# A recurrence's level products two slots later, and the weight cuts moved behind them

**Profiler page.** The page is one execution under the profiler, slowest core; times in us unless marked ns, Lnnn a source line. Parts: engine busy times, 40 slices in busy tenths (PEclk is TensorE's granted clock), DMA queues, the critical chain, the costliest instruction groups (busy, mean ns, idle before and its releaser), DMA issues.

```text
span 1191.3 us, 19612 instructions; the slowest of 8 cores (1178.7 to 1191.3 us)
## 1 busy us (share of the span) xinstructions
PE 1047.9 (88%) x8242; PEld 781.5 (66%) x8242; DVE 797.2 (67%) x1076; ACT 620.9 (52%) x714; POOL 63.6 (5%) x137
## 2 busy tenths in 40 slices
PE   4999999999899999999999999997767767777787
PEld 3867766778667787667877677765544545445475
DVE  4678643567434675346754399898778777777777
ACT  5554233532335433343423485876666666666675
POOL 0101001101011110110100100000000000000000
PEclk8899899999899999998999998999999999999989
DMA  8433542234422244222351899999999999999994
GB/s 248 137 124 102 124 143 79 72 90 107 134 73 62 88 137 121 88 58 94 93 148 55 276 329 344 340 337 347 337 336 345 339 338 342 342 334 344 339 336 153
DMA packets 71393, 245.24 MB, mean 206 GB/s; under 512 B 31589, under 2 KB 33509, under 8 KB 49541
## 3 DMA queue, kind: packets, MB, share of 16 engines
q1 hardware_dynamic: 58506, 243.20, 62.7%
q10 hardware_dynamic: 12800, 0.79, 0.7%
HBM read 240.75 MB, written 3.21 MB: 205 GB/s over the span
## 4 chain that ended last, share of the span: by engine, by line
DMA 33%; PE 32%; DVE 22%; ACT 7%; issue 3%; ACTq 1%; SPq 1%; POOL 0%; DVEq 0%
DMA raw_ring<-w_up 10%; PE bank L405 7%; PE bank L402 7%; PE bank L454 6%; DMA raw_ring<-w_down 6%; DMA raw_ring<-w_gate 6%; PE bank L406 5%; DVE w_lo L1454 5%; DMA raw<-w_mix 3%; DVE last_lo L1454 2%; DVE w_lo_more L1454 2%; DMA raw_ring<-ple_gate 2%; DVE w_lo L397 2%; ACT w_hi L1450 2%; DMA block_t<-keys_scratch 1%
## 5 line engine op out<-in xcount | busy, mean ns | idle before, releaser
L402 PE MATMUL bank<-in_hl,w_hi 128*128 128x512 f32 x544 | 243.7, 448 | 31.3 <-DVE in_hl L2068 15.5
L405 PE MATMUL bank<-in_hl,w_hi 128*128 128x512 f32 x544 | 232.2, 427 | 0.0
L406 PE MATMUL bank<-in_hl,w_lo 128*128 128x512 f32 x544 | 219.3, 403 | 0.0
L1454 DVE TENSOR_TENSOR w_lo<-raw_ring,w_hi 128x2048 fp32r<-128x2048 f32 x73 | 167.1, 2289 | 32.5 <-ACT w_hi L1450 32.4
L1450 ACT ACTIVATE w_hi<-raw_ring 128x2048 fp32r<-128x2048 f32 x73 | 139.4, 1910 | 52.4 <-DMA raw_ring<-w_down 19.0
L402 PEld LDWEIGHTS bank<-in_hl,w_hi 128*128 128x128 f32 x544 | 105.4, 194 | 82.8 <-issue 13.5
L405 PEld LDWEIGHTS bank<-in_hl,w_hi 128*128 128x128 f32 x544 | 105.5, 194 | 30.7 <-issue 7.0
L1470 PE MATMUL bank<-w_hi,hn_hl 128*128 128x512 f32 x208 | 89.4, 430 | 35.6 <-DVE w_lo L1454 35.2
L406 PEld LDWEIGHTS bank<-in_hl,w_lo 128*128 128x128 f32 x544 | 105.2, 193 | 20.1
L391 ACT ACTIVATE w_hi<-raw 128x1024 fp32r<-128x1024 f32 x70 | 73.5, 1052 | 79.3 <-DMA raw<-w_mix 77.7
L397 DVE TENSOR_TENSOR w_lo<-raw,w_hi 128x1024 fp32r<-128x1024 f32 x70 | 92.4, 1327 | 29.4 <-ACT w_hi L391 28.9
(11 more groups left out here) (278 smaller groups left out, 1875.7 us busy)
## 6 DMA issues: line engine op xcount, KB each, us to landing
raw<-w_mix SPq DMA_DIRECT2D x104, 512.0 KB, 4.3
raw_ring<-w_down SPq DMA_DIRECT2D x40, 1024.0 KB, 23.5
raw_ring<-w_gate SPq DMA_DIRECT2D x39, 1024.0 KB, 23.4
raw_ring<-w_up SPq DMA_DIRECT2D x38, 1024.0 KB, 23.3
raw_ring<-w_out SPq DMA_DIRECT2D x15, 1024.0 KB, 9.1
raw_ring<-ple_gate SPq DMA_DIRECT2D x14, 1024.0 KB, 23.8
raw<-w_up SPq DMA_DIRECT2D x6, 1024.0 KB, 23.1
raw<-w_gate SPq DMA_DIRECT2D x5, 1024.0 KB, 24.0
```

The costliest lines, as they stand in the source:

```text
L402: nc.tensor.matmul(out, w_h, x_hi, start=start, stop=False, skip_group_check=True)
L405: nc.tensor.matmul(out, w_h, x_lo, start=False, stop=False, skip_group_check=True)
L406: return nc.tensor.matmul(out, w_l, x_hi, start=False, stop=stop, skip_group_check=True)
L1454: nc.vector.tensor_tensor(lo_slot(n), raw_slot(n), hi_slot(n).bitcast(F32), ALU.subtract).then_inc(lo_ready, 1)
```

**Starting point.**

| | us |
|---|---|
| median of 3 runs (1186.5 to 1187.51) | 1186.54 |
| the profiled execution's own time | 1193.08 |
| its span, slowest core (all cores 1178.7 to 1191.3) | 1191.3 |
| TensorE matmul busy | 1047.9 (88%) |
| VectorE busy | 797.2 (67%) |
| ScalarE busy | 620.9 (52%) |
| GpSimd busy | 63.6 (5%) |

**Task.**

```python
u = rmsnorm(h, attn_norm_g) @ w_in                # RWKV and attention share one projection
...
def step(state, inp):                             # rwkv7_scan, one token
    r_t, w_t, k_t, v_t, kk_t, a_t = inp
    sa = einsum('bhvk,bhk->bhv', state, -kk_t)
    state = (state * w_t[:, :, None, :]
             + sa[..., None] * (kk_t * a_t)[:, :, None, :]
             + v_t[..., None] * k_t[:, :, None, :])
    y_t = einsum('bhvk,bhk->bhv', state, r_t)
    return state, y_t
...
h = h + concat([y_rwkv, y_fox]) @ w_out
h = h + (silu(hn @ w_gate) * (hn @ w_up)) @ w_down
h = h + sigmoid(rmsnorm(h) @ ple_gate_w + b) * e
```

**Modification.** The level products move from slots 45, 48, 51, 54 to 47, 50, 53, 56. Of the recurrence, the steps in slots 57, 58 and 72 go, and 67, 71 and 75 (in slab Q1) come. The fetch of V is issued ahead of the load of slab 10 instead of behind it. The roundings and subtractions of slabs 10 to 13 stand later; those of the other slabs are where they were.

```diff
-round_at = lambda s: (2, 9) if s in (2, 5) else (12, 14) if s == 8 else (0, 8)
-subtract_at = lambda s: (10, 13) if s in (2, 5) else (13, 15) if s == 8 else (3, 10)
+def cut_steps(usual, *special):
+    steps = {(s, kt): (s + 2, half) for s in range(12) for half, kt in enumerate(usual)}
+    moved = [(slab, half) for slab, half, _, _ in special]
+    steps = {at: piece for at, piece in steps.items() if piece not in moved}
+    steps.update({(s, kt): (slab, half) for slab, half, s, kt in special})
+    return steps
+
+ROUND_STEPS = cut_steps((0, 8), (4, 0, 2, 2), (4, 1, 2, 9), (7, 0, 5, 2), (7, 1, 5, 9),
+                        (10, 0, 9, 0), (10, 1, 9, 3), (11, 0, 9, 13), (11, 1, 10, 2),
+                        (12, 0, 10, 10), (12, 1, 11, 1), (13, 0, 11, 6), (13, 1, 11, 11))
+SUBTRACT_STEPS = cut_steps((3, 10), (4, 0, 2, 10), (4, 1, 2, 13), (7, 0, 5, 10), (7, 1, 5, 13),
+                           (10, 0, 9, 6), (10, 1, 9, 10), (11, 0, 9, 14), (11, 1, 10, 4),
+                           (12, 0, 10, 12), (12, 1, 11, 3), (13, 0, 11, 8), (13, 1, 11, 13))
...
-X_SLOTS, D_SLOTS = (45, 51), (48, 54)
-CHAIN_SLOTS = [*range(57, 64), 72, *range(80, 96)]
+X_SLOTS, D_SLOTS = (47, 53), (50, 56)
+CHAIN_SLOTS = [*range(59, 64), 67, 71, 75, *range(80, 96)]
...
                     if s == 7:
                         store_solved(g)
                         fetch_T(g)
+                        fetch_V(g)
                     if slab_of(g, s) + 3 < IN_SLABS:
                         load_slab(sp, slab_of(g, s) + 3, between=(lambda: take_blocks(g)) if s == 6 else None)
                     elif s == 6:
                         take_blocks(g)
-                    if s == 7:
-                        fetch_V(g)
...
-                        if kt in round_at(s) and slab_of(g, s) + 2 < IN_SLABS:
-                            round_slab(act, slab_of(g, s) + 2, halves=(round_at(s).index(kt),))
+                        slab, half = ROUND_STEPS.get((s, kt), (IN_SLABS, 0))
+                        if slab_of(g, slab) < IN_SLABS:
+                            round_slab(act, slab_of(g, slab), halves=(half,))
...
-                if kt in subtract_at(s) and slab_of(g, s) + 2 < IN_SLABS:
-                    subtract_slab(dve, slab_of(g, s) + 2, halves=(subtract_at(s).index(kt),))
+                slab, half = SUBTRACT_STEPS.get((s, kt), (IN_SLABS, 0))
+                if slab_of(g, slab) < IN_SLABS:
+                    subtract_slab(dve, slab_of(g, slab), halves=(half,))
```

**Forecast.** The prediction took TensorE's matmuls to bound the kernel up to the output projection. Shorter T, V and state waits summed to about 6 to 7.4 us, 7 taken, giving 1180 us, range 1174.5 to 1186.5.

**Outcome.** New time over old: 0.9908, so faster.

The changed kernel took 1180.02 us (median of 7 runs, 1175.24 to 1206.53) against 1189.3 us for the kernel before in the runs taken with it; the ratio is 0.9908, 95% interval 0.9884 to 0.9932, so about 11 us were won (0.0092 x 1189; the medians alone differ by 9.3). On another chip the same pair gave 0.9903 (0.9868 to 0.9937).

What follows compares the result with a forecast made beforehand.

Steps and rivals of the forecast that it cites:

- TensorE sets the order in the first half: Up to the output projection, matmuls set the order; the tail starts when this part ends and should move with it.
- two slots shorten the wait for T: At the first level product: two slots, 1.4 us of matmuls, cut the 7.9 us wait by 3.3 to 4.7 us.
- T may also land a little sooner: T coming back from DRAM: a possible earlier landing, given with the sum's 7 us taken; no size of its own.
- both V waits go: At the second product: V requested directly behind T, its product two slots later; 2.2 us of waits in two groups vanish.
- ScalarE's copy becomes prompt: The level copy no longer follows slab 10's rounding, which came after ScalarE sat 7.91 us for its load; no separate gain.
- the state wait gives 0.5 us: TensorE's wait for the new state, 1.6 us before the change: 0.5 us of it counted as won.
- The recurrence steps in the narrow slab: Three recurrence steps in Q1, whose slots are short: listed as a risk, slack between steps expected to cover copy and update.
- The feared way: Slab 11's second half lands late in Q1, ScalarE blocks recurrence copies; TensorE held 12 us in all, 1191 us; slower 0.08.
- The sum: Savings on the T, V and state waits around the change: about 6 to 7.4 us, 7 taken.
- the premise that only time in which TensorE stands still can be won: Up to the output projection: only TensorE's idle time can be won, since the change removes no work.

**Why the prediction was right, and where a term was missing.**

Main cause. The kernel became about 11 us faster (ratio 0.9908, 0.9884 to 0.9932) because TensorE stalls less at the first level product, and a stall there is on average paid twice, as idle time and as a lower clock. With only the four level products put back two slots the kernel was 7 to 8 us slower than the changed one beside it (1186.5 against 1178.96 us, ratios to the kernel before 0.997 and 0.9903): in its trace 4.2 us per core are the wait for T, and 3.3 us a lower granted clock in the same slab, 3.0 of them from the start of that wait on. With only the fetch of V put back behind the weights it was about 3 us slower (0.9931 against 0.9908). In the kernel before, the slab took 16.65 to 20.15 us on the slowest core, at 0.79 to 1.00 of the clock; without a stall it takes 13.41 us at 1.00.

- That TensorE sets the order in the first half, and that what it wins there reaches the end: right. The group slabs became 11.3 us shorter, the part behind them 1.9.
- That two slots shorten the wait for T by 3.3 to 4.7 us: right. Over eight cores it fell from 6.75 to 3.44 us, by 3.3; with the two slots alone put back it was 4.2 us longer than in the changed kernel.
- That T may also land a little sooner: wrong. It lands 5.5 us after its request instead of 5.2.
- That both V waits go: right, from 2.3 us to none. With the fetch of V alone put behind the weights again they were 2.0 us, and with the level products in their old slots and V fetched early there were none, so the order of the requests did it; the two slots that the forecast also named did little. The Trainium skill, DMA: Bandwidth & Descriptors, section "Queues, rings and completion order", says that a DMA engine consumes the descriptors of one ring in ring order; the traces agree, the first of V's transfers landing 7.0 us after its request behind 1 MB of weights and 5.1 us ahead of it.
- That ScalarE's copy becomes prompt once the roundings stand behind it: right, but it is a need and not a gain by itself. In the kernel before, no wait of TensorE for that copy shows, as V came later. With the roundings alone put back, and V fetched first, it waited 12.1 us per core for it, and the kernel took 1203.92 us, 1.0051 times the kernel before (1.0025 to 1.0078).
- That the state wait gives 0.5 us: mis-sized. It fell from 1.6 to 0.15 us, though the slabs behind the first level product became only 0.4 us shorter. The recurrence steps in the narrow slab were no risk but a need: with the level products and the recurrence steps back and the roundings late, the state wait was 4.1 us; with the level products alone back it was 0.4.
- The feared way, ScalarE standing in front of slab 11's late half: did not happen. The narrow slabs grew by 4.1 us and the slab before them shrank by 4.0, the work that moved.
- The sum: the waits that went are 7.0 us (3.3, 2.3 and 1.45), the 7 that was forecast. But the kernel won about 11. The step that missed is the premise that only time in which TensorE stands still can be won; the missing term is the clock, whose loss in the slabs with the first level product fell from 6.5 to 1.5 us per core. Of these 5.0 us, 4.0 come from the start of the wait for T on (4.6 to 0.65); the other 1.0 lies ahead of it, where the loss differs from run to run (0.8 to 2.0 us) and its cause stays open. The trace of the kernel before held it, in the granted clock of those slabs, and the sum had counted idle time only. The range held because it was wide enough, not because this was foreseen. That the time came out at the forecast 1180 us is luck: the kernel before took 1189.3 us in the runs taken with the changed one, 2.8 more than the 1186.54 that the forecast started from, and this hid most of the missing term.

That the stall brings the clock down is shown twice. With the roundings put back a stall of 12.1 us per core came up in the next slab and the low clock with it: that slab lost 8.1 us per core to it, against 0.4 in the changed kernel. And with eight unused matmuls ahead of the wait for T, in the kernel before, the loss in the slabs with that wait fell from 6.6 to 3.0 us on the four cores that can be compared, and from the start of the wait on from 5.4 to 2.1; the kernel's time stayed the same (0.999, 0.9956 to 1.0024), since the fill itself cost 5.6 us. Not every stall is paid twice: in the kernel before, over eight cores and four groups, clock was lost from the wait for T on in all six slabs in which it was over 3 us, in 10 of 16 with 1 to 3 us, and in none of the ten with less or no wait. What decides between the 16 is not shown. The Trainium skill, TensorE: Matmul & The Clock Gate, Part 1, describes the clock as released by activity and throttled when the engine idles; that agrees with these runs, in which the matmuls behind a 4.00 us wait came 0.43 us apart instead of 0.23, at a granted clock of 0.50.

**What to carry to other kernels.**

Read the granted clock of a slab beside its idle time: where TensorE is the bound, the price of a stall can be both, and the time that a slab takes without one (here 13.41 us) shows it at once. A fetch with a consumer close behind belongs ahead of bulk loads that have slack, and on an in-order engine so does a copy on which the bound engine waits. Moves of this kind hang together: the level products, the fetch of V and the roundings, each put back alone, left 3 to 17 us on the table, and the recurrence steps had to move because the roundings did.

**What the runs showed that was not expected.**

The clock's share was large for such short stalls: T waits of at most 4.4 us, 6.75 us per core in all, came with 6.5 us of clock loss in the same slabs, 4.6 of it from the start of the wait on. Filling that wait with unused work kept part of the clock (3.0 us lost instead of 6.6 on four cores) but gained no time, as the fill was as long as what it saved. The waits for V, up to 1.8 us long, cost no clock by themselves: in the ten slabs with a T wait below 1 us or none, nothing was lost from that point on, and the next slab lost 0.1 us per core in all. And T's wait, with the same program, differs from core to core, 3.5 to 9.8 us before: a term read from one core is good to about a factor of two.
